# Two row norms moved into the stages before them, in a two-layer transformer step on one core

### What does this kernel compute?

```python
z = rms_norm(x, norm_mix_g[l]) @ w_in[l]          # input projection
x = x + concat(nsa(z), mlstm(z)) @ w_out[l]       # output projection
mkv = memory_kv(mem_prompt, norm_mem_g[l], xa_wkv[l], xa_kn_g[l])
q = rms_norm(rms_norm(x, norm_xa_g[l]) @ xa_wq[l], xa_qn_g[l])   # query norm, cross queries
x = x + softmax(q @ mkv.k) @ mkv.v @ xa_wo[l]     # cross attention
x = x + square(relu(rms_norm(x, norm_mlp_g[l]) @ mlp_w1[l])) @ mlp_w2[l]
```

### What does the change do?

The query norm is done by `TileNorm` inside the output projection, and the norm of the next layer's input projection inside the second MLP stage (in the first layer: in the block that loads the inputs). Both take the sample tile first. `in4` and `qk0`, the first two weights of the input projection, are loaded by the layer before, and for the first layer ahead of everything. The layer is one block; ScalarE clears the semaphores of earlier stages within later ones. The diff, cut to its core:

```diff
+AHEAD = ("in4", "qk0")
...
-RING = [("in4", 0), ("qk0", 1), ("qk1", 2), ("in0", 3), ("in1", 0), ("in2", 1), ("in3", 2), ("cmpw", 3),
-        ("cmp0", 0), ("cmp1", 1), ("cst", 2), ("cmp2", 0), ("cmp3", 1), ("cmp4", 0), ("cmp5", 1), ("cmp6", 0), ("cmp7", 1),
+RING = [("in4", 0), ("qk0", 3), ("qk1", 2), ("in0", 1), ("in1", 0), ("in2", 3), ("in3", 2),
+        ("cmp0", 0), ("cmpw", 3), ("cmp1", 1), ("cst", 2), ("cmp2", 0), ("cmp3", 1), ("cmp4", 0), ("cmp5", 1), ("cmp6", 0), ("cmp7", 1),
...
+        def load_ahead(sp, l, n, arrives):
+
+            w, at = CH_AT[n][1], {"in4": 0, "qk0": CH_AT["in4"][1]}[n]
+            src = din["ahead"][bass.ds(l, 1), :, at:at + w].rearrange("a p w -> (a p) w")
+            sp.dma_start(ring[:, SLOT[n], 0:w], src).then_inc(arrives, 16)
...
+        def projection_stage(stage, units, needs, norm, padding, after):
...
+            nth, cnt, steps = [], {"a": 0, "d": 0}, []
             for i, u in enumerate(units):
                 cnt[u[2]] += 1
                 nth.append(cnt[u[2]])
-                while t < min(needs[i] + 2, tiles):
-                    steps.append(("tile", t))
-                    t += 1
                 steps.append(("unit", i))
+                if i < 3:
+                    steps.append(("tile", i + 2))
...
+                norm.copy_a(act, 1)
...
+                norm.copy_d(dve, 1)
+                norm.rows(dve, link, 3)
+                link(nc.vector.memset(padding, 0.0))
                 for kind, i in steps:
                     if kind == "tile":
-                        mean(i + 2)
-                        rows(i + 1)
-                        dve.wait_ge(tp, 2 * i + 2)
-                        nc.vector.tensor_copy(hT[:, 4:8, i * P:i * P + P], half_tile(i, 1)).then_inc(ed, 1)
-                    elif units[i][2] == "d":
+                        norm.copy_d(dve, i)
+                        if i == 2:
+                            norm.rows(dve, link, 4)
...
             def square(self, act, n):
                 t = self.order[n]
-                if n >= 2:
-                    act.wait_ge(self.turned, 2 * n - 2)
-                nc.scalar.activation(hn[:, n % 2, :], x[:, t, :], ACT.Square, accum_out=stat[:, t:t + 1]).then_inc(self.squares, 1)
+                nc.scalar.activation(squared, x[:, t, :], ACT.Square, accum_out=stat[:, t:t + 1]).then_inc(self.squares, 1)
                 act.wait_ge(self.squares, n + 1)
                 nc.scalar.activation(stat[:, 24 + t:25 + t], stat[:, t:t + 1], ACT.Sqrt, bias=cs("eps"),
                                      scale=1.0 / D).then_inc(self.root, 1)
 
             def rows(self, dve, link, n):
                 t = self.order[n]
-                if n == 0:
+                if n == 0 and self.gain_ready:
                     dve.wait_ge(*self.gain_ready)
                 dve.wait_ge(self.root, n + 1)
                 link(nc.vector.reciprocal(stat[:, 32 + t:33 + t], stat[:, 24 + t:25 + t]))
+                if n >= 2:
+                    dve.wait_ge(self.turned, 2 * n - 2)
...
+                    if g == LAST:
+                        arrived(pe, name(g))
+                        sample_products(g)
+                    for m in (1, 6, 5, 7, 2, 3, 4) if g < LAST else (1, 2, 6, 5, 3, 7, 4):
                         if g >= 2 or m > 2:
                             product(m, g)
-                        if m == 2 and g % 2 and g > 1:
+                        if m == 2 and g % 2 and 1 < g < LAST:
                             sample_products(g)
+                pe.wait_ge(freed[1], 2)
+                pe.wait_ge(freed[2], 2)
+                in_norm.turn(pe, 0)
+                in_norm.turn(pe, 1)
...
+                arrived(act, "w2_2")
+                for s in used:
+                    act.sem_clear(s)
                 for h in range(2):
+                    if h:
+                        act.wait_ge(prm_ld, 32)
                     act.wait_ge(m_ok[1], h + 1)
                     if h:
                         act.wait_ge(x_out, 1)
                     nc.scalar.copy(U, both(1)).then_inc(freed[1], 1)
+                    if h:
+                        act.wait_ge(tiles_out, 1)
+                        in_norm.square(act, 0)
                     act.wait_ge(m_ok[5], h + 1)
                     nc.scalar.copy(V5, both(5)).then_inc(freed[5], 1)
-                act.wait_ge(prm_ld, 32)
+                    if h:
+                        act.wait_ge(tiles_out, 2)
+                        in_norm.square(act, 1)
+                        in_norm.square(act, 2)
+                        act.wait_ge(tiles_out, 3)
+                        in_norm.square(act, 3)
+                        in_norm.square(act, 4)
+                        in_norm.copy_a(act, 0)
...
+                    samples = sum_groups(x[0:NS, TP, 512 * h:512 * h + 512], 512, onto=True)
+                    if h:
+                        dve.wait_ge(smp, 2)
+                        samples(link, nc.vector, ps[:, 7, :]).then_inc(tiles_out, 1)
                     dve.wait_ge(freed[1], h + 1)
                     link(add(X(1, 1), U))
+                    if h:
+                        add_product(X(1, 1), 2)
                     add_product(U, 6)
                     dve.wait_ge(freed[6], h + 1)
                     link(add(X(1, 2), U))
+                    if h:
+                        dve.wait_ge(prm_ld, 32)
+                        in_norm.rows(dve, link, 0)
                     dve.wait_ge(freed[5], h + 1)
                     link(add(X(1, 2), V5))
+                    if h:
+                        dve.wait_ge(m_ok[3], 2)
+                        dve.wait_ge(freed[2], 2)
+                        add(X(1, 2), both(3)).then_inc(tiles_out, 1)
                     dve.wait_ge(m_ok[7], h + 1)
                     nc.vector.tensor_tensor(U3, both(7), U, ALU.add).then_inc(freed[7], 1)
                     dve.wait_ge(freed[7], h + 1)
                     link(add(X(2, 2), U3))
                     link(add(X(2, 2), V5))
                     link(add(X(2, 1), U3))
+                    if h:
+                        dve.wait_ge(m_ok[4], 2)
+                        add(X(2, 1), both(4)).then_inc(tiles_out, 1)
+                        in_norm.rows(dve, link, 1)
+                        in_norm.copy_d(dve, 0)
+                        in_norm.rows(dve, link, 2)
+                        return
...
+        in_norm = TileNorm("in_norm", (TP, 0, 1, 2, 3), (0, 1))
...
+                for n in AHEAD:
+                    load_ahead(sp, 0, n, first)
+                sp.wait_ge(first, 128)
 
             @block.vector
             def _(dve):
 
-                dve.wait_ge(first, 96)
+                dve.wait_ge(first, 128)
                 link = idx_chain(dve)
                 link(nc.vector.tensor_scalar(row[:, :], gpage[:, 0:DB], 8, -8 * POOL, ALU.mult, ALU.add))
                 link(nc.vector.tensor_tensor(row[:, :], row[:, :], gpage[:, DB:2 * DB], ALU.add))
-
-        def output_projection(l):
+                in_norm.rows(dve, link, 0)
+                in_norm.rows(dve, link, 1)
+                in_norm.copy_d(dve, 0)
+                in_norm.rows(dve, link, 2)
+
+            @block.scalar
+            def _(act):
+                act.wait_ge(first, 128)
+                for n in range(TT):
+                    in_norm.square(act, n)
+                in_norm.copy_a(act, 0)
+
+            @block.tensor
+            def _(pe):
+                pe.wait_ge(first, 128)
+                in_norm.turn(pe, 0)
+                in_norm.turn(pe, 1)
...
+                order = norm.order if c else tuple(range(TT))
+                for t in order:
...
+                    if i == 7:
+                        norm.turn(pe, 0)
                     if i == 8:
                         turn_keys()
+                        norm.turn(pe, 1)
+                norm.turn(pe, 2)
...
+                arrived(act, "wqo")
+                for s in used:
+                    act.sem_clear(s)
+                act.sem_inc(a_cleared, 1)
                 act.wait_ge(sq_ok, 1)
                 nc.scalar.activation(stat[:, 80:88], stat[:, 40:48], ACT.Sqrt).then_inc(kn, 1)
-                act.wait_ge(kn_ok, 1)
-                store_memory(act, l)
+                for n in range(TT):
+                    act.wait_ge(ev, TT + n + 1)
+                    norm.square(act, n)
+                    if n == 1:
+                        act.wait_ge(kn_ok, 1)
+                        store_memory(act, l)
+                    if n >= 2:
+                        norm.copy_a(act, n - 2)
...
+                    n = i - TT
+                    if n >= 1:
+                        norm.rows(dve, link, n - 1)
+                    if n >= 2 and n < TT:
+                        norm.copy_d(dve, n - 2)
...
+                product(0)
+                norm.turn(pe, 3)
+                product(1)
+                norm.turn(pe, 4)
+                for i in range(2, TT):
+                    product(i)
```

(191 more changed lines are left out.)

98 lines of the change are left out of this document (39 added, 59 removed).

### What did one profiled run look like?

The page is one execution under the profiler, slowest core; times in us unless marked ns, Lnnn a source line. Parts: engine busy times, 40 slices in busy tenths (PEclk is TensorE's granted clock), DMA queues, the critical chain, the costliest instruction groups (busy, mean ns, idle before and its releaser), DMA issues. The chain is left out here.

```text
span 2475.2 us, 34267 instructions
## 1 busy us (share of the span) xinstructions
PE 2239.3 (90%) x11772; PEld 1620.9 (65%) x11772; DVE 1212.4 (49%) x2780; ACT 536.6 (22%) x1274; POOL 153.2 (6%) x277
## 2 busy tenths in 40 slices
PE   6999988888887999999979999888889779999997
PEld 5744776755444788888766457676554447888886
DVE  2453443466337655445434535435562466544453
ACT  2221322264113211100022104123540141110000
POOL 0001011321000000000000010113210000000000
PEclk9999899898998999999989989998989989999999
DMA  5213123535222022221031221235452121122111
GB/s 222 71 62 102 39 90 102 179 116 197 102 111 77 35 92 79 83 102 69 1 159 70 69 95 52 90 109 167 144 185 112 77 77 68 69 72 113 68 68 43
DMA packets 79386, 237.45 MB, mean 96 GB/s; under 512 B 13689, under 2 KB 55994, under 8 KB 68482
## 3 DMA queue, kind: packets, MB, share of 16 engines
q1 hardware_dynamic: 54882, 175.90, 19.9%
q0 software_dynamic: 12544, 41.96, 5.3%
q10 hardware_dynamic: 11808, 17.56, 2.1%
HBM read 223.30 MB, written 20.40 MB: 98 GB/s over the span
## 5 line engine op out<-in xcount | busy, mean ns | idle before, releaser
L334 PE MATMUL ps<-ring,hT 128*128 128x512 f32 (+5 forms) x1152 | 369.6, 541 | 0.0
L334 PEld LDWEIGHTS ps<-ring,hT 128*128 128x128 f32 (+1 forms) x1152 | 176.6, 173 | 178.8 <-issue 168.0
L819 PE MATMUL ps<-ring 128*128 128x256 f32 x1024 | 275.4, 412 | 0.0
L2333 PE MATMUL ps<-hT,ring 128*128 128x272 f32 x1024 | 244.7, 397 | 1.8 <-DVEq L230 1.8
L2333 PEld LDWEIGHTS ps<-hT,ring 128*128 128x128 f32 x1024 | 197.0, 193 | 43.5 <-issue 2.5
L819 PEld LDWEIGHTS ps<-ring 128*128 128x128 f32 x1024 | 199.1, 205 | 31.5 <-issue 5.3
L256 POOL DMA_DIRECT2D ring<-in_cx x128 | 69.0, 539 | 1451.1 <-issue 1451.1
L2478 PE MATMUL ps<-ring,arena 128*128 128x256 f32 x640 | 148.1, 379 | 2.2 <-DVEq L230 2.2
L2478 PEld LDWEIGHTS ps<-ring,arena 128*128 128x128 f32 x640 | 121.4, 190 | 19.4 <-issue 3.0
L2333 PE MATMUL ps<-arena,ring 128*128 128x272 f32 x512 | 122.7, 393 | 3.5 <-DVE arena L2394 3.5
L334 PE MATMUL ps<-hT,ring 128*128 128x272 f32 x512 | 117.9, 393 | 0.0
(11 more groups left out here) (441 smaller groups left out, 3256.4 us busy)
## 6 DMA issues: line engine op xcount, KB each, us to landing
ring<-in_wst SPq DMA_DIRECT2D x54, 2048.0 KB, 7.9
ring<-in_cx SPq DMA_DIRECT2D x128, 128.0 KB, 2.0
ring<-in_cx POOLq DMA_DIRECT2D x128, 128.0 KB, 2.3
ring<-in_kx SPq DMA_DIRECT2D x128, 64.0 KB, 1.9
ring<-in_kx POOLq DMA_DIRECT2D x128, 64.0 KB, 2.2
ring<-in_mkv SPq DMA_DIRECT2D x4, 2048.0 KB, 7.9
out_win_s<-in_win SPq DMA_DIRECT2D x16, 508.0 KB, 7.9
ring<-in_cT SPq DMA_DIRECT2D x2, 2048.0 KB, 9.0
```

The costliest lines, as they stand in the source:

```text
L334: ins = nc.tensor.matmul(bank[rows, 0:n], a, b, start=(m < groups), stop=(m >= len(mms) - groups))
L819: ins = nc.tensor.matmul(self.sums(k)[:, :, at:at + NC_S + 1], w, tok[:, j % 8, k], start=False, stop=(j == J - 1))
L2333: ins = nc.tensor.matmul(bank(s, m), w[:, k, :], b[:, k, :], start=(k == 0), stop=(k == 3))
```

### What were the times without the change?

| | before |
|---|---|
| median of 3 (lowest to highest) | 2478.62 us (2476.08 to 2487.11) |
| the profiled execution / its span | 2476.87 us / 2475.2 us |
| TensorE matmul busy | 2239.3 us, 90% |
| TensorE weight load busy (overlaps matmul) | 1620.9 us, 65% |
| VectorE busy | 1212.4 us, 49% |
| ScalarE busy | 536.6 us, 22% |
| DMA moved | 237.45 MB, mean 96 GB/s |

### What was expected?

The tensor engine was taken as busy for 90% of the span, so only its idle time around the norms could change. Terms -23 - 1 + 9 + 8 = -7 us gave 2472 us, between 2459 and 2483.

### Faster or slower?

The edit saved 1.1% of the run time.

The changed kernel took 2453.14 us (median of 5, 2444.68 to 2457.43) beside 2476.08 us before: ratio 0.9894, 95% interval 0.9866 to 0.9923. In a second measurement it took 2447.49 us beside 2479.39 us: ratio 0.9878, interval 0.9848 to 0.9908. So it is some 1.1% faster, 23 to 32 us; the forecast was 2472 us, with a range from 2459 to 2483 us. The profiled execution, 2444.68 us, is the fastest of the first five.

What follows compares the result with a forecast made beforehand.

Steps and rivals of the forecast that it cites:

- three places where TensorE's idle time changes: Idle spots around the norms: output projection to first query product, the boundary between layers, and the start behind the input loads.
- Middle of the layer: Output projection to query stage: first query product about 9 us earlier, query tail 2.5 us shorter; 11.5 us a layer gained.
- Start: Kernel start: waiting for 3.2 MB of weights, with five squares before the barrier, brings the first product about 8 us later.
- Norm behind the last MLP products: After the second MLP stage: additions, three row passes and five squares in series end about 10 us later than additions before.
- the layer boundary: Between layers: the norm's 10 us move ahead of the boundary, what follows shrinks equally; 1 us gained from fewer semaphores to clear.
- the end of the kernel: Last layer, ahead of the final store: the same 10 us of norm computed for nothing; 9 us lost.
- The rival: ScalarE alone clearing first-stage semaphores ahead of the key root stalls the projection 12 us a layer: about 2496 us; slower 0.10.

### Why was the prediction wrong: two terms mis-sized, one gain not seen?

The forecast was 2472 us, 7 us less than before by its sum; the kernel took 2453.14 us against 2476.08, ratio 0.9894 (0.9866 to 0.9923). The main cause of the speed-up is the middle of each layer: with the query norm inside the output projection and no block boundary behind it, the stretch from the projection's first product to cross attention fell from 118.45 to 105.57 us and from 118.37 to 107.17 us. The main cause of the miss is the order of the tiles in the input projection, of which the forecast said nothing: it counted three places where TensorE's idle time changes, and this is a fourth, worth 8.8 us. Next to it stands the norm behind the last MLP products, whose price was set too high; that is worth 7.8 us at two places.

- *Middle of the layer, forecast 11.5 us a layer: right.* Measured 12.9 and 11.2 us. The forecast had the first query product 9 us earlier and 2.5 us from the tail; layer 2 shows 8.7 and 2.5 us. It isn't one thing: with the norm back at the head of the query stage, and all else kept, the stretch was 5.4 and 3.3 us longer and the kernel took 2459.76 us; with the block boundary put back and the norm left in the projection it was 3.7 us longer in each layer (in layer 1 against a second trace of the changed kernel, by which the 5.4 us would be 3.9) and took 2463.87 beside 2447.49 us. By the traces a tail shorter by some 3 us makes most of the rest: from the last query product's end to cross attention 8.5 us before (1977.28 to 1985.76) and 5.3 after (1946.45 to 1951.71), since the sample tile with its four-step addition now comes first there. That part was not tried alone.
- *Start, forecast 8 us lost: right.* The first product came at 32.86 in place of 24.87 us. With the first norm waiting for the inputs alone it came at 24.74 us, and the kernel took 2440.23 us: the loss was the wait for the 3.2 MB of weights ahead of the norm. The five squares, which the forecast named beside it, still stand ahead of the barrier there and lose nothing against the kernel before.
- *Norm behind the last MLP products, forecast 10 us in series: the term was too large.* The last turn ended 6.8 us after the last product, 6.1 us more than the additions' 0.7 us before. The forecast put additions, row passes and squares behind the last products. The trace shows many of them beside those: the last seven products, of eight matmuls each, take from 1213.87 to 1226.22 us, and in that time the sample sums, seven additions, three of the five squares and the first of the three row passes ran already. So the layer boundary gained 4.7 us, not 1, and the end of the kernel lost 4.9, not 9.
- *Input projection: the step that was missing.* The moved norm takes the sample tile first, and with it the order of the units in every weight chunk. Before, the projection ended with the sample tile's short products (1.92 us), and behind them VectorE had 2.5 us of the rotation of the third key group and 2.8 us of sample sums left: TensorE idled 5.73 us. With a full tile last it idled 1.16 us. Put back alone, sample tile last, the idle time was 5.74 us and the kernel took 2462.86 us, 9.7 more. Taken over alone in the kernel before, the idle time was 1.16 us and it took 2467.47 beside 2475.09 us (ratio 0.9968, 0.9957 to 0.9978). By the traces the stretch that ends with this wait is 4.3 to 4.4 us shorter a layer, 8.6 to 8.8 us in all, near what the two times show (9.7 and 7.6 us).
- *The clock behind it.* TensorE's clock is at one of two levels: 2.4 GHz, a granted clock of 1.00, or 1.2 GHz, 0.50. The first two products behind the wait took 2.04 us in both kernels with the sample tile last, and the granted clock was 0.50 over the first fourteen products (1459.85 to 1467.53) in the kernel before; with the sample tile first they took 1.09 us, and over the same products the granted clock was 1.00 (1440.22 to 1445.33) in the changed kernel. So the clock stood at the lower level after the long wait and at the higher one after the short. The Trainium skill's page "TensorE: Matmul & The Clock Gate", Part 1, says the same of its cause, that "the default state is throttled, and activity releases the throttle"; the traces agree, with 5.73 us of idleness ahead of 0.50 and 1.16 us ahead of 1.00. The whole stretch behind the wait took 102.5 to 103.9 us in the traces of both kernels with the sample tile last, at a granted clock of 0.86 to 0.87; with it first 97.0 to 101.6 us, at 0.89 to 0.94, in the traces of all kernels with that order. That this shortens the whole kernel is not shown: with the order alone changed, the stretches behind were 9.1 us shorter in two layers, but the rest of that span was 10.1 us longer.
- *The rival.* The feared stall by ScalarE's clearing of the semaphores did not come: in layer 2 the key root started at 1898.77, when VectorE's last step ahead of it had ended at 1898.73, and the projection's products followed one another.

```profile
1898.56 0.17 DVE L2135 TENSOR_SCALAR stat<-stat 128x8 f32<-128x8 f32 x1
1898.77 0.21 ACT L2699 ACTIVATE stat<-stat 128x8 f32<-128x8 f32 x1 [5.70 <-DVE stat L2135]
```

The terms of the profiled execution: 8.0 at the start, -24.1 in the middles, -4.7 at the layer boundary, +4.9 at the end, -8.8 in the input projections, together -24.7 us. The forecast's sum was -7: of the 17.7 us between them the input projections are 8.8, the norm behind the last MLP products 7.8 (3.7 at the boundary, 4.1 at the end) and the middles 1.1. The profiled span is shorter by 32.2 us. The other 7.5 us lie outside these terms: the stretch behind the input projection, at its higher granted clock, is 9.3 us shorter in two layers, and all others together are 1.8 us longer. That the terms come near the difference of the medians (22.9 us) is in part luck, as the profiled execution lies 8.5 us under its kernel's median.

### What carries over to other kernels?

When a change reorders units inside a pipelined stage, ask what the last unit leaves for the engine behind it: end a stage with the unit whose products are long and whose eviction is short, so that post-processing of the others is hidden. Work moved ahead of a barrier counts only by what is left of it when the last product ends; lay its steps beside the products, with their measured length, before adding them up. A block boundary with cleared semaphores was worth about as much here, 3.7 us a layer in the traces, as overlapping the whole norm, 3.3 to 5.4 us.

### What did the runs show that was not expected?

Executions of one kernel spread by 0.5% with the mean granted clock: five of the changed kernel took 2444.68, 2452.65, 2453.14, 2453.66 and 2457.43 us at 0.953, 0.951, 0.951, 0.949 and 0.946. The Trainium skill's page "TensorE: Matmul & The Clock Gate", Part 1, calls the number of slow matmuls at a kernel's start run-variable; no run here counted those. What these runs show is the mean granted clock of whole executions changing from one to the next, and with it a single profiled span that lies 8 us off its kernel's median.
